# Pairing the sliding-window attention jobs of a two-block transformer kernel

**Trace summary.** The page is one execution under the profiler, slowest core; times in us unless marked ns, Lnnn a source line. Parts: engine busy times, 40 slices in busy tenths (PEclk is TensorE's granted clock), DMA queues, the critical chain, the costliest instruction groups (busy, mean ns, idle before and its releaser), DMA issues.

```text
span 1022.0 us, 16518 instructions
## 1 busy us (share of the span) xinstructions
PE 1004.7 (98%) x6105; PEld 864.1 (85%) x6105; DVE 836.3 (82%) x1653; ACT 670.1 (66%) x1351; POOL 51.4 (5%) x48
## 2 busy tenths in 40 slices
PE   8999999999999999999999999999999999999997
PEld 6878879877888888888879999888887999888886
DVE  6889858868999999999979776896668878598584
ACT  6475556557889898898854776735455577753542
POOL 1202000011010020020000000000100000000010
PEclk9999999999999999999999999999999999999999
DMA  8543363445999999999935433333445443333321
GB/s 350 207 165 124 121 237 106 157 165 214 391 391 339 405 348 380 396 352 393 357 119 194 154 136 124 124 124 124 140 169 186 166 150 139 105 139 129 124 83 42
DMA packets 32082, 211.31 MB, mean 207 GB/s; under 512 B 3584, under 2 KB 3584, under 8 KB 9216
## 3 DMA queue, kind: packets, MB, share of 16 engines
q1 hardware_dynamic: 30416, 204.22, 53.3%
q10 hardware_dynamic: 1584, 6.00, 1.7%
HBM read 209.16 MB, written 1.05 MB: 206 GB/s over the span
## 4 chain that ended last, share of the span: by engine, by line
PE 88%; DVE 6%; ACT 2%; issue 1%; POOL 1%; DMA 0%; DVEq 0%; POOLq 0%; ACTq 0%
PE ps L593 24%; PE ps L595 23%; PE ps L594 23%; PE ps L1078 4%; PE ps L598 4%; PE ps L760 2%; PE ps L790 2%; DVE w_lo L452 2%; PE ps L1066 1%; PE ps L814 1%; POOL stat L464 1%; DMA head<-in_head 0%; PE ps L1038 0%; PE ps L1040 0%; PE ps L1105 0%
## 5 line engine op out<-in xcount | busy, mean ns | idle before, releaser
L452 DVE TENSOR_TENSOR w_lo<-ring,w_hi 128x512 fp32r<-128x512 f32 (+1 forms) x624 | 394.4, 682 | 68.9 <-ACT w_hi L2015 67.0
L2015 ACT ACTIVATE w_hi<-ring 128x512 fp32r<-128x512 f32 (+1 forms) x624 | 354.9, 623 | 110.4 <-PE ps L595 103.1
L593 PE MATMUL ps<-w_hi,op_rows 128*128 128x512 f32 (+2 forms) x784 | 308.1, 393 | 5.9 <-DVE op_rows L452 1.8
L595 PE MATMUL ps<-w_hi,op_rows 128*128 128x512 f32 (+2 forms) x784 | 301.4, 384 | 0.0
L594 PE MATMUL ps<-w_lo,op_rows 128*128 128x512 f32 (+2 forms) x784 | 300.5, 383 | 0.0
L593 PEld LDWEIGHTS ps<-w_hi,op_rows 128*128 128x128 f32 x784 | 147.4, 188 | 38.3 <-DVE w_lo L452 4.7
L595 PEld LDWEIGHTS ps<-w_hi,op_rows 128*128 128x128 f32 x784 | 147.3, 188 | 30.0
L594 PEld LDWEIGHTS ps<-w_lo,op_rows 128*128 128x128 f32 x784 | 147.6, 188 | 26.7
L593 PE MATMUL ps<-op_rows,w_hi 128*128 128x256 f32 x544 | 158.6, 292 | 0.0
L594 PE MATMUL ps<-op_rows,w_hi 128*128 128x256 f32 x544 | 153.8, 283 | 0.0
L595 PE MATMUL ps<-op_rows,w_lo 128*128 128x256 f32 x544 | 153.8, 283 | 0.0
(11 more groups left out here) (264 smaller groups left out, 1209.3 us busy)
## 6 DMA issues: line engine op xcount, KB each, us to landing
ring<-in_panels SPq DMA_DIRECT2D x161, 1024.0 KB, 5.0
keys<-in_panels SPq DMA_DIRECT2D x16, 1024.0 KB, 7.3
two_ends<-in_panels SPq DMA_DIRECT2D x16, 1024.0 KB, 7.7
cst<-in_c ACTq DMA_DIRECT2D x1, 1229.0 KB, 9.0
ring<-in_panels ACTq DMA_DIRECT2D x2, 512.0 KB, 5.6
buf_a<-in_pre ACTq DMA_DIRECT2D x2, 512.0 KB, 6.2
keys<-in_post ACTq DMA_DIRECT2D x2, 512.0 KB, 3.8
out<-head SPq DMA_DIRECT2D x2, 512.0 KB, 2.6
```

Source lines behind the costliest of these rows:

```text
L452: return V.tensor_tensor(o, a, b, op)
L593: T.matmul(o, l[0], r[0], start=start, stop=False)
L595: return T.matmul(o, l[1], r[0], start=False, stop=stop)
L2015: return A.activation(o, a, ACT.Copy, scale=scale)
```

**Old kernel.**

- measured time, median of 3: 1023.99 us
- span of the profiled execution: 1022.0 us
- TensorE (PE) busy: 1004.7 us, 98%
- VectorE (DVE) busy: 836.3 us, 82%
- ScalarE (ACT) busy: 670.1 us, 66%
- chain that ended last, PE's share: 88%
- granted TensorE clock, all 40 slices: 9 tenths or more
- attention jobs of the first layer, PE: 565.2 to 639.9 us

**Task.**

```python
def hybrid_layer(x, w_in, w_out, g_pre, g_post, lb, g_head, sinks):
    h = rms_norm_2(x, g_pre)
    proj = jnp.einsum('bsd,de->bse', h, w_in)
    q_h, f_h, i_h, z_h, q_a, k_a, v_a, z_a = jnp.split(proj, SPLIT_POINTS, axis=-1)
    o_h = hgrn2(q_h, f_h, i_h, lb)          # a gated recurrence, 8 heads of 128
    o_h = rms_norm_2(o_h, g_head).reshape(B, S, HG_WIDTH).astype(z_h.dtype) * jax.nn.silu(z_h)
    ...
    # 16 query heads of 64, 2 key heads, window of 128 keys, one sink per head
    o_a = sliding_window_attention(q_a, k_a, v_a, sinks).astype(z_a.dtype) * jax.nn.silu(z_a)
    y = jnp.einsum('bse,ed->bsd', jnp.concatenate([o_h, o_a], axis=-1), w_out)
    return x + rms_norm_2(y, g_post)
```

**Change tried.** The eight jobs of a layer go in four pairs. Pair n starts at take 13 + 5n of the layer. Behind its first take stand the values of both jobs of the pair before and the scores of both jobs of this pair. The first job's turn stands at the fourth take (3), the second job's at the fifth (4), directly in the take of its `weigh`. To let two score results stand side by side, an even job has banks 2 and 3 and an odd job banks 4 and 5, for its scores and then for its transposes; the two value results share bank 6, a half each. The takes of the steps, counted from the layer's start:

| job | scores | scores_out | weigh | turn | turn_out | values | values_out |
|---|---|---|---|---|---|---|---|
| 2, before | 17 | 18 | 19 | 20 | 21 | 24 | 25 |
| 3, before | 19 | 20 | 22 | 23 | 24 | 26 | 27 |
| 7, before | 28 | 29 | 30 | 30 | 31 | 32 | 33 |
| 2, after | 18 | 19 | 20 | 21 | 22 | 23 | 24 |
| 3, after | 18 | 20 | 22 | 22 | 23 | 23 | 24 |
| 7, after | 28 | 30 | 32 | 32 | 33 | 33 | 34 |

```diff
--- before.py
+++ after.py
@@ -91,8 +91,8 @@
 
 ATT_1 = ((14, 16, 17, 19), (16, 18, 19, 21), (18, 20, 21, 23), (20, 22, 23, 25), (23, 25, 25, 27), (25, 27, 27, 29),
          (27, 29, 29, 31), (29, 31, 31, 33), (31, 33, 33, 35), (33, 35, 35, 37), (35, 37, 37, 39), (37, 39, 39, 41))
-ATT_2 = ((13, 15, 16, 19), (15, 17, 18, 22), (17, 19, 20, 24), (19, 22, 23, 26), (22, 24, 25, 28), (24, 26, 27, 30),
-         (26, 28, 29, 32), (28, 30, 30, 32))
+PAIR_AT, PAIR_STEP = 13, 5
+PAIR = ((0, 1, 2, 3, 4, 5, 6), (0, 2, 4, 4, 5, 5, 6))
 
 
 
@@ -174,6 +174,18 @@
         table[take] = [x for x in table[take] if x[0] not in order] + mine
 
 
+def at_pairs(table, first_job, first_take):
+    names = ("scores", "scores_out", "weigh", "turn", "turn_out", "values", "values_out")
+    order = ("turn_out", "values_out", "weigh", "scores_out", "turn", "values", "scores")
+    for n in range(SWA_PAIRS // 2):
+        for e in range(2):
+            for name, take in zip(names, PAIR[e]):
+                table.setdefault(first_take + PAIR_STEP * n + take, []).append((name, first_job + 2 * n + e))
+    for take in table:
+        mine = sorted((x for x in table[take] if x[0] in order), key=lambda x: order.index(x[0]))
+        table[take] = [x for x in table[take] if x[0] not in order] + mine
+
+
 def beside_block1():
     table = {3: [("lower", 0)], 5: [("fox_sums", 0)], 7: [("fox_norms", 0)], 9: [("fox_sums", 1), ("fox_q", 0)],
              11: [("forget", 0), ("fox_norms", 1)], 12: [("log_in", 0), ("nsa_gates", 0)], 13: [("fox_k", 0)],
@@ -198,7 +210,7 @@
     b, j0 = T_L2 + L2_TAKES * l, L1_JOBS + SWA_PAIRS * l
     table = {b + take: [(name, (l, i))] for take, name, i in (
         (4, "rope", 0), (7, "swa_sides", 0), (8, "rope", 1), (9, "rope", 2), (10, "swa_sides", 1), (11, "swa_sides", 2))}
-    at_takes(table, [(j0 + i, tuple(b + take for take in takes)) for i, takes in enumerate(ATT_2)])
+    at_pairs(table, j0, b + PAIR_AT)
     for take, name, i in ((13, "za_on", 0), (20, "za_on", 1), (31, "qf_on", 0), (33, "qf_bound", 0), (33, "qf_on", 1),
                           (34, "qf_bound", 1), (37, "att_split", 0), (39, "att_split", 1)):
         table.setdefault(b + take, []).append((name, (l, i)))
@@ -484,11 +496,17 @@
             c = a * D + k * P
             return att_hi[:, c:c + P], att_lo[:, a, ZQA + k * P:ZQA + (k + 1) * P]
 
-        def ends(job):
-            return (job - L1_JOBS) % SWA_PAIRS - SWA_PAIRS + 2 if job >= L1_JOBS else -1
+        def paired(job):
+            return job >= L1_JOBS
+
+        def score_bank(job):
+            return 2 + 2 * (job % 2) if paired(job) else 2
+
+        def turn_bank(job):
+            return score_bank(job) if paired(job) else 4
 
         def value_of(job):
-            c = S if ends(job) == 1 else 0
+            c = job % 2 * S if paired(job) else 0
             return ps[:, 6, c:c + S]
 
         def pt_of(job):
@@ -732,7 +750,10 @@
                 i.then_inc(side_T, 1)
 
             def scores(job):
-                pe.wait_ge(score_in, job)
+                if paired(job):
+                    pe.wait_ge(turn_out, job - 1)
+                else:
+                    pe.wait_ge(score_in, job)
                 if job < FOX_JOBS:
                     pe.wait_ge(side, 5)
                     pe.wait_ge(forget_b, 1)
@@ -757,7 +778,7 @@
                 for a, lo, n in ((1, 0, S), (0, S, P)):
                     for e in range(2):
                         half = slice(e * HD, (e + 1) * HD)
-                        m = T.matmul(ps[:, 2 + e, lo:lo + n], q(a)[half, :], k[half, 0:n], start=True, stop=plain)
+                        m = T.matmul(ps[:, score_bank(job) + e, lo:lo + n], q(a)[half, :], k[half, 0:n], start=True, stop=plain)
                     if plain:
                         continue
                     for e in range(2):
@@ -768,15 +789,16 @@
 
             def turn(job):
                 pe.wait_ge(weighed, job + 1)
-                pe.wait_ge(turn_out, job)
+                if not paired(job):
+                    pe.wait_ge(turn_out, job)
                 for e in range(2):
                     for i, c in enumerate((S, 0, P)):
-                        m = turn128(ps[:, 4 + e, i * P:(i + 1) * P], s_of(job)[:, e * 384 + c:e * 384 + c + P])
+                        m = turn128(ps[:, turn_bank(job) + e, i * P:(i + 1) * P], s_of(job)[:, e * 384 + c:e * 384 + c + P])
                 m.then_inc(turn_mm, 1)
 
             def values(job):
                 pe.wait_ge(turn_out, job + 1)
-                pe.wait_ge(value_out, job - (1 if ends(job) == 1 else 0))
+                pe.wait_ge(value_out, job - job % 2 if paired(job) else job)
                 if job < FOX_JOBS:
                     c, v3 = ZFV + 2 * job * HD, z3
                 elif job < L1_JOBS:
@@ -1367,7 +1389,8 @@
                                                    ALU.mult, ALU.add)
                 else:
                     dve.wait_ge(ld_2, 48)
-                    i = tt(sc3, ps[:, 2:4, 0:384], c2("band").rearrange("p (e c) -> p e c", e=2), ALU.add)
+                    b = score_bank(job)
+                    i = tt(sc3, ps[:, b:b + 2, 0:384], c2("band").rearrange("p (e c) -> p e c", e=2), ALU.add)
                 i.then_inc(score_in, 1)
                 dve.wait_ge(score_in, job + 1)
                 dv(V.tensor_reduce(mx[:, 2:4], sc3[:, :, 0:S], AX, ALU.max))
@@ -1405,7 +1428,7 @@
 
             def values_out(job):
                 o = value_of(job)
-                dve.wait_ge(value_mm, job + (2 if ends(job) == 0 else 1))
+                dve.wait_ge(value_mm, job - job % 2 + 2 if paired(job) else job + 1)
                 if job < FOX_JOBS:
                     hi, lo = fox_rows(job)
                     dve.wait_ge(value_hi, job + 1)
@@ -2066,7 +2089,8 @@
             def turn_out_(job):
                 act.wait_ge(turn_mm, job + 1)
                 act.wait_ge(value_mm, job - 1)
-                copy(pt_of(job).rearrange("p (e c) -> p e c", e=2), ps[:, 4:6, 0:384]).then_inc(turn_out, 1)
+                b = turn_bank(job)
+                copy(pt_of(job).rearrange("p (e c) -> p e c", e=2), ps[:, b:b + 2, 0:384]).then_inc(turn_out, 1)
 
             def gates_on(n):
                 for b in range(2):
```

**Predicted.** TensorE was taken to bound the kernel; waits of 6.3 + 3.7 us less 0.5 and 1.6 gave 7.9 us per layer, about 16 in all, 1040 us, shaded to 1039. The range was 1029 to 1046 us.

**After the run.** Slower: a run takes 2.2% more time than it did.

The paired kernel took 1047.47 us (median of 4 runs, 1045.66 to 1048.05), the kernel before 1024.08 us in the same comparison. The ratio is 1.0222, with a 95% interval of 1.0209 to 1.0234: 23.4 us slower. The profiled execution was the fastest of the four, 1045.66 us, with a span of 1043.8 us against 1022.0 before. The forecast had the direction, but its 1039 us was too low and its range ended at 1046.

The account below looks back on a forecast made before the run.

Parts of the forecast that it names:

- The waits of the second turns: At each pair's second turn, TensorE waits for the second weigh: 1.4, 3.0, 1.2 and 0.7 us, about 6 us per layer.
- The wait of the last values: In the last pair, both turn_outs stand behind take 31's sigmoids on ScalarE (5.6 us): some 3.7 us more waiting per layer.
- The saving of the pairing: On TensorE, fewer switches between big and small products save 1.6 us per layer, 3.2 in all.
- the sum: Per layer, 6.3 second turns + 3.7 last values - 0.5 vanished waiting ahead of the recurrence's levels - 1.6 saving = 7.9 us.
- The way to the other side: Rival: VectorE and ScalarE run far enough ahead, only the saving stays, 1020.8 us; chance of a faster kernel 0.08.

**Why the prediction was wrong.**

The forecast was 1039 us, 1029 to 1046; measured were 1047.47 us against 1024.08 for the kernel before. The main cause of the slowdown is the one foretold: TensorE, the bound of the kernel, waits for two chains on the other engines, 18.4 us in the two layers where it had waited 0.9. The size was missed, because waiting TensorE also drops to half clock, and the forecast kept it at full clock throughout.

**The waits of the second turns: right.** The step was that the second job's scores are handled only after the first job's weigh, and that its own weigh then stands behind a take's splitting, 0.7 us too late at best and up to 3.0 where Silu stands in ScalarE's way, 6.3 us per layer in all. The profile shows 1.81, 2.95, 1.06 and 0.58 us in layer 1, 6.4 in sum, and 6.7 in layer 2. With only the second weigh moved ahead of the splitting, the kernel took 1029.85 us in place of 1047.47 and no turn waited: this order is the main cause. Moved by itself it was worth 17.6 us; moved in a kernel whose sigmoids already stood early, 15.2 (1037.86 to 1022.67). In the longest wait a table load of 1.28 us and a Silu of 1.06 us do stand on ScalarE ahead of the copies that the splitting needs.

**The wait of the last values: right, a little too large.** The step was that both last turn_outs stand behind 5.6 us of sigmoids, for 3.7 us of waiting. It was 2.7 in layer 1 and 2.6 in layer 2. TensorE came to these values 16.7 us behind the paired scores (forecast about 16), while the sigmoids began 11.3 us behind them, as forecast. With only the sigmoids moved ahead of the turn_outs, these waits were gone and the kernel took 1037.86 us; with both orders mended it took 1022.67.

**The saving of the pairing: right, a little too small.** Estimated were 1.6 us per layer. With both orders mended and TensorE's program unchanged, the stretch from a layer's first scores to its first level took 78.7 us without the listed waits, against 80.8 in the kernel before: 2.1.

**The step that failed: the sum took every wait at its own length, with TensorE at full clock.** It added 6.3 + 3.7 - 0.5 - 1.6 = 7.9 us per layer and had no term for the clock. With the measured terms alone it would be 9.2 - 0.5 - 2.1 = 6.6, or 13.2 us in all, but the spans of the profiled runs differ by 21.8 (1043.8 against 1022.0). Most of the rest is the granted clock. In the profiled run it fell three times to 1.2 GHz, behind or between such waits, for 17.1 us together. With the waits kept and filled with throw-away products, the two stretches from first scores to first level took 88.68 and 88.95 us in place of 91.27 and 92.98, so the falls cost 6.6 us there. The remaining 2 us or so are what waits take beyond their listed length: about 0.2 us at a turn, an estimate of 1.7 us for the eight turns that waited. The other three runs had lower mean clocks still (0.990, 0.989 and 0.989 against 0.991) and took 1.2 to 2.4 us longer than the profiled one, which brings the median to 1047.47.

That idleness is what lowers the clock at these waits was tested by itself: with the waits kept and filled, the kernel took 1039.77 us, 7.7 less, at a mean clock of 0.999 in the profiled run. That is within 1 us of the forecast 1039 and inside its range, so the clock alone is what took the time out of it. That the rest of the sum came so close is partly luck: the wait of the last values, taken 1.0 us too long per layer, made up for the cost of waits beyond their length, which the sum did not have.

The Trainium skill says in "TensorE: Matmul & The Clock Gate", section "What's actually happening", that the array runs at 1.2 or at 2.4 GHz, and that a monitor of how busy it has been decides. The traces agree on the two levels, 0.50 and 1.00. In the paired kernel's profile the low one appears in or behind these waits and after TensorE's last product. One fall does not fit so plainly: with only the sigmoids moved, the profiled run also had a clock of 0.57 at 230 to 234 us, behind a wait of 0.51 us. The same wait brought none in the kernel before and in the paired one, and the cause of that fall stays open.

**The way to the other side.** The forecast's strongest rival was that both chains arrive in time, with 1020.8 us; a faster kernel had a chance of 0.08. The orders that were chosen did not allow it. With the two orders mended the kernel came to 1022.67 us, which is 1.7 us faster than the kernel before (1024.35 beside it). What still kept it from the rival's time is 1.36 us of waiting of the last turn and 0.45 of one values step in each layer.

**What to carry to other kernels.**

Where two small jobs are put side by side on the bound engine, follow the second one's chain through the other engines: it starts after the first one's, and one position in another engine's order (a weigh ahead of, not behind, a take's splitting) decided 15 to 18 us here. Count waits of TensorE like these, many of them 2 to 3 us long, as dearer than their length: here 18.4 us of waits brought 6.6 us of lost clock with them in the profiled run, and cheap products that fill a wait which can't be removed gave 7.7 us of the median back. Look at the granted clock in short stretches: the page's slices of 26 us showed nothing of two falls of 7 us.

**What the runs showed of the hardware.**

- The clock stays low while TensorE works again (3.4 us at 840 us, 6.9 us at 648 and 6.8 us at 908 in the paired kernel), which is why it costs time: at 652 to 656 us it is busy 4.00 of 4.00 us at a clock of 0.50.
- Whether a wait brings a fall is not fixed by its length. The wait of 2.95 us of the second pair was followed by a clock of 1.00 in the paired kernel, and one of 2.94 us at the same place by 0.61 with the sigmoids moved; the paired kernel with its sigmoids moved varied by 4.3 us over its four runs, in step with its mean clock (0.992 to 0.997), while the kernel with both orders mended varied by 0.6 us over ten.
- A table load of ScalarE between sigmoid and Silu is 1.28 us, and the next activation follows within 0.02 us (641.42 + 1.28 = 642.70, next start 642.71). The Trainium skill, "ScalarE: Activation LUTs", section "What ACT_TABLE_LOAD costs", has about 1283 ns for the load, which agrees, and about 1380 ns more for a drain, which does not show in this trace: the activation ahead of the second load ends at 644.71 and the load starts at 644.73. The measured gaps decide.
